# A two-layer decoder step: sample taps inside the channel steps, norm statistics two pairs behind, gate code two tiles ahead, half of the next values ahead of attention

**Profiler page.** How to read it: one execution, slowest core, us unless ns; L and a number is a source line. 1 busy time by engine, 2 the same in 40 slices (tenths; PEclk the granted TensorE clock), 3 DMA queues, 4 the chain that set the end, 5 groups by cost and what they waited for, 6 DMA issues and landing times.

```text
span 1029.5 us, 17657 instructions; the slowest of 8 cores (1018.8 to 1029.5 us)
## 1 busy us (share of the span) xinstructions
PE 930.0 (90%) x5600; PEld 503.0 (49%) x5654; DVE 538.9 (52%) x972; ACT 468.0 (45%) x956; POOL 215.5 (21%) x182
## 2 busy tenths in 40 slices
PE   2889999999899999999999989989879698999995
PEld 1455555555444444545544445445556365554442
DVE  3577656556436555555444344434323733257778
ACT  4573222222346655565464454442333133567454
POOL 0000000000112222221000000007445243049283
PEclk9999999999899999999999999989999899999998
DMA  7536987600213344333111111334778587763345
GB/s 185 128 116 108 169 143 123 114 11 1 82 35 120 126 131 136 125 123 114 41 45 42 44 42 42 80 93 138 173 178 194 135 172 208 166 194 111 143 157 207
DMA packets 60822, 120.83 MB, mean 117 GB/s; under 512 B 6622, under 2 KB 40447, under 8 KB 58653
## 3 DMA queue, kind: packets, MB, share of 16 engines
q1 hardware_dynamic: 50717, 75.47, 24.1%
q0 software_dynamic: 10016, 44.23, 21.4%
HBM read 108.32 MB, written 40.63 MB: 145 GB/s over the span
## 4 chain that ended last, share of the span: by engine, by line
PE 75%; ACT 10%; DVE 5%; issue 5%; DMA 3%; SPq 0%; ACTq 0%; DVEq 0%
PE ps L675 21%; PE ps L717 14%; PE ps L933 9%; PE ps L786 6%; PE ps L796 6%; PE ps L970 6%; PE ps L993 4%; DMA ud<-sb_uc 2%; DMA sb_xr<-x 1%; ACT L1174 1%; PE ps L947 1%; ACT sb_xn L1172 1%; ACT sb_om L1137 1%; DVE sb_scct L1640 1%; DVE sb_ystage L1625 1%
## 5 line engine op out<-in xcount | busy, mean ns | idle before, releaser
L675 PE MATMUL ps<-sb_hT,sb_Wsc 128*128 128x416 bf16 (+1 forms) x1280 | 230.0, 343 | 4.7 <-DVE sb_hT L1349 4.6
L717 PE MATMUL ps<-sb_rr,sb_hT 128*128 128x512 bf16 (+1 forms) x789 | 184.8, 386 | 1.6 <-issue 0.2
L675 PEld LDWEIGHTS ps<-sb_hT,sb_Wsc 128*128 128x128 bf16 x1280 | 126.7, 99 | 106.7 <-issue 11.8
L717 PEld LDWEIGHTS ps<-sb_rr,sb_hT 128*128 128x128 bf16 (+1 forms) x816 | 79.4, 99 | 92.7 <-issue 10.4
L933 PE MATMUL ps<-sb_hT,sb_rr 128*128 128x416 bf16 (+1 forms) x640 | 115.2, 342 | 9.3 <-DVE sb_uc L1616 9.3
L933 PEld LDWEIGHTS ps<-sb_hT,sb_rr 128*128 128x128 bf16 x640 | 63.1, 99 | 59.2 <-issue 12.2
L624 POOL TENSOR_TENSOR sb_Wcv<-sb_eye,sb_wtap 128x1280 bf16<-128x1280 f32 x32 | 74.6, 2375 | 51.2 <-DMA sb_wtap<-wtap 39.5
L1172 ACT ACTIVATE sb_xn<-sb_xt 128x1024 bf16<-128x1024 f32 x16 | 16.9, 1057 | 131.0 <-PE ps L809 104.8
L1616 DVE SCALAR_TENSOR_TENSOR sb_uc<-ps,sb_smalls,sb_sg 128x416 bf16<-128x416 f32 (+1 forms) x40 | 37.8, 947 | 67.6 <-ACT sb_sg L1275 67.6
L1275 ACT ACTIVATE sb_sg<-ps,sb_smalls 128x416 f32<-128x416 f32 (+1 forms) x40 | 24.2, 604 | 95.1 <-PE ps L933 95.0
L786 PE MATMUL ps<-sb_Wob,sb_yT 128*128 128x512 bf16 (+1 forms) x270 | 65.7, 386 | 0.1
(11 more groups left out here) (228 smaller groups left out, 1380.7 us busy)
## 6 DMA issues: line engine op xcount, KB each, us to landing
sb_xr<-x SPq DMA_DIRECT2D x16, 512.0 KB, 5.2
sb_xt<-x SPq DMA_DIRECT2D x16, 512.0 KB, 3.7
sb_s0r<-sgla POOLq DMA_DIRECT2D x32, 256.0 KB, 3.3
glas<-sb_s0r POOLq DMA_DIRECT2D x32, 256.0 KB, 3.3
x1d<-sb_xt SPq DMA_DIRECT2D x16, 512.0 KB, 2.8
sb_rr<-x1d SPq DMA_DIRECT2D x16, 512.0 KB, 5.5
yd<-sb_ystage SPq DMA_DIRECT2D x64, 128.0 KB, 3.1
sb_ybl<-yd SPq DMA_DIRECT2D x32, 256.0 KB, 4.6
```

The costliest lines, as they stand in the source:

```text
L675: mm = pe.matmul(bk(key)[:, :n], Wsc[c % 3][:, g, kc, :], hT[:, kc, 416 * b:416 * b + n], start=(kc == 0), stop=(kc == 7))
L717: mm = pe.matmul(bk((nm, t))[:nt(t), :], hT[:, kc, col0(t):col0(t) + nt(t)], WG[nm][:, kc, :], start=(kc == 0), stop=(kc == 7))
```

**Starting point.**

- time, median of 3 runs: 1030.55 us (1029.67 to 1032.94)
- profiled execution, its own time: 1030.73 us
- its span, slowest core (core 6): 1029.5 us; the other cores 1018.8 to 1025.3 us
- granted TensorE clock: 0.977 on core 6, 0.980 to 0.987 on the others
- PE / DVE / ACT / POOL busy, core 6: 930.0 / 538.9 / 468.0 / 215.5 us
- chain that ended last: PE 75%, ACT 10%, DVE 5%, issue 5%, DMA 3%

**Computes.**

```python
# layer 0, GLA half (4 heads, dk 128, dv 256)
q, k, v, g, a_low, ... = split(rmsnorm(x) @ w_in_a)
log_a = log_sigmoid(a_low @ w_gate_up + b_gate_up) / 16      # a_low: the gate code, 16 wide
b     = cumsum(log_a) in a block
S_t   = diag(a_t) S_{t-1} + k_t^T v_t ;  o_t = q_t S_t       # computed in blocks
o     = rmsnorm_per_head(o) * silu(g)
x     = x + concat([o, short_conv]) @ w_out_a
# layer 1, Conformer conv module
a, ag, z = split(rmsnorm(x) @ w_in_c + b_in_c)
u = a * sigmoid(ag)
y = causal_dwconv31(u) + b_dw       # prompt; a sample: 30 cached rows and its own u
y = silu(layernorm(y)) * silu(z)
x = x + y @ w_out_c + b_out_c ;  out = rmsnorm(x)
```

**Change tried.** There are four parts. (1) The sample taps run channel block by channel block: block c - 2 in the middle of step c (2 to 7) after piece 3, each with a reduction of its own, blocks 6 and 7 and the final sum at the end of steps 7 and 8. (2) `pe_stat` runs two pairs behind the convolution instead of one, with three `yst` buffers. (3) Gate code and gate projection of tile t + 2 (`a`, `la`) move from the start of tile t + 1 to the end of tile t; ScalarE takes its first part (`act_front1`) ahead of the norm of the tile before (`act_x1`). (4) The first half of the next tile's values (`v0`) moves ahead of `pe_o`. The order of the ring of banks follows. A 1 KB gap is put into the memory of the last stage.

```diff
-    yst = [sb("yst%d" % i, [128, 2, 512], BF16, esC1) for i in range(2)]
+    yst = [sb("yst%d" % i, [128, 2, 512], BF16, esC1) for i in range(3)]
...
+    sb("gap0", [128, 256], F32, esC2)
...
         for t in range(16):
             nx = t < 15
-            if nx:
-                pe_low(t + 1)
             pe_sc(t)
             if t >= 2:
                 pe_h1(t - 2)
-            if nx:
-                pe_la(t + 1)
...
+            if nx:
+                pe_proj(t + 1, "v0")
             pe_o(t)
             pe_ds(t, 0)
             if nx:
-                pe_proj(t + 1, "v0")
                 pe_b(t + 1)
...
             pe_omT(t)
+            if t < 14:
+                pe_low(t + 2)
             pe_out_y(t, 1)
             pe_out_o(t, 0)
+            if t < 14:
+                pe_la(t + 2)
             pe_out_o(t, 1)
...
             for g in range(4 * c - 4, 4 * c):
                 if g >= 0:
                     pe_conv(g)
-                if g > 0:
-                    pe_stat(g - 1)
+                if g > 1:
+                    pe_stat(g - 2)
...
         pe_z(0, 4)
+        pe_stat(30)
         pe_stat(31)
...
         for t in range(16):
             nx = t < 15
+            if nx:
+                act_front1(t + 1)
             if t > 0:
                 act_x1(t - 1)
             if t == 12:
                 act_x1(16)
             if nx:
-                act_front1(t + 1)
                 act_v(t + 1, 0)
...
-                    if g >= 2:
-                        act.wait_ge(S("pe_stat"), g - 1)
+                    if g >= 3:
+                        act.wait_ge(S("pe_stat"), g - 2)
...
             dve_omT(t)
+            if t < 14:
+                dve_low(t + 2)
             dve_out(t, 0)
...
-    def dve_taps_s():
-        dve.wait_ge(S("scct_in"), 16)
-        for c in range(8):
-            dve.tensor_tensor(out=scct[:, c], in0=scct[:, c], in1=...wdT[:, c, 0:30]..., op=ALU.mult)...
-        dve.wait_ge(S("dve_scct"), 8)
-        dve.tensor_reduce(out=yss[:]..., in_=scct[:]..., axis=mybir.AxisListType.X, op=ALU.add)...
+    def dve_taps_s(c):
+        if c == 0:
+            dve.wait_ge(S("scct_in"), 16)
+        dve.tensor_tensor(out=scct[:, c], in0=scct[:, c], in1=...wdT[:, c, 0:30]..., op=ALU.mult)...
+        dve.wait_ge(S("dve_scct"), c + 1)
+        dve.tensor_reduce(out=yss[:, c, :], in_=scct[:, c], axis=mybir.AxisListType.X, op=ALU.add)...
...
                 if c < 8:
                     dve_u(c, b)
+                if 2 <= c < 8 and b == 3:
+                    dve_taps_s(c - 2)
+                if c >= 7 and b == 4:
+                    dve_taps_s(c - 1)
+                if (c, b) == (8, 4):
+                    dve_sum_s()
...
             for g in range(4 * c - 4, 4 * c):
                 if g >= 0:
                     dve_yst(g)
-            if c == 4:
-                dve_taps_s()
-            if c == 7:
-                dve_sum_s()
```

More of the change, by code:

```diff
@@ L264, in build_nc @@
     for key in (("a", 16), ("la", 16), ("a", 0), ("la", 0), ("q", 16), ("k", 16), ("b", 0), ("bl", 0), ("q", 0), ("k", 0),
-                ("v0", 16), ("v1", 16), ("pt", 16), ("pt2", 16), ("tqk", 0), ("v0", 0), ("v1", 0), ("us", 0), ("us", 1), ("up", 0)):
+                ("v0", 16), ("v1", 16), ("pt", 16), ("pt2", 16), ("tqk", 0), ("v0", 0), ("v1", 0), ("a", 1), ("la", 1), ("us", 0), ("us", 1), ("up", 0)):
         r5(key)
@@ L268, in build_nc @@
         nx = t < 15
-        if nx:
-            r5(("a", t + 1))
         r5(("sc", t))
@@ L273, in build_nc @@
             r5(("h1", t - 2))
-        if nx:
-            r5(("la", t + 1))
         if t < 8:
@@ L287, in build_nc @@
             r5(("h1", 16))
+        if nx:
+            r5(("v0", t + 1))
         U.take(("o0", t), 5)
@@ L291, in build_nc @@
         if nx:
-            r5(("v0", t + 1))
             r5(("b", t + 1))
@@ L316, in build_nc @@
         r5(("omT", t))
+        if t < 14:
+            r5(("a", t + 2))
         r5(("out1", t))
+        if t < 14:
+            r5(("la", t + 2))
     for st in range(9):
@@ L858, in pe_P2 @@
         pe_proj(0, "v1")
+        pe_low(1)
+        pe_la(1)
         pe.wait_ge(S("dve_us"), 16)
@@ L957, in pe_stat @@
             for s in range(2):
-                mm = pe.matmul(bk("st%d" % i)[:, 0:256], phase[:], yst[g % 2][:, i, 256 * s:256 * s + 256], start=(g == 0 and s == 0), stop=(g == 31 and s == 1))
+                mm = pe.matmul(bk("st%d" % i)[:, 0:256], phase[:], yst[g % 3][:, i, 256 * s:256 * s + 256], start=(g == 0 and s == 0), stop=(g == 31 and s == 1))
             if g == 31:
@@ L1282, in act_C @@
                     act.wait_ge(*is_read(("cy", g)))
-                    if g >= 2:
-                        act.wait_ge(S("pe_stat"), g - 1)
+                    if g >= 3:
+                        act.wait_ge(S("pe_stat"), g - 2)
                     src = ystage[(c - 1) % 2][:, 2 * b:2 * b + 2, :].rearrange("k s n -> k (s n)")
-                    act.copy(out=yst[g % 2][:, 0, :], in_=src).then_inc(S("act_yst"), 1)
-                    act.activation(out=yst[g % 2][:, 1, :], in_=src, func=AF.Square).then_inc(S("act_yst"), 1)
+                    act.copy(out=yst[g % 3][:, 0, :], in_=src).then_inc(S("act_yst"), 1)
+                    act.activation(out=yst[g % 3][:, 1, :], in_=src, func=AF.Square).then_inc(S("act_yst"), 1)
         act.wait_ge(*is_full("sts"))
@@ L1540, in dve_P2 @@
         dve_tqk(0)
+        dve_low(1)
         for t in range(16):
@@ L1545, in dve_P2 @@
                 dve.tensor_copy(out=obsb[:], in_=bk("ob")[:, 0:128]).then_inc(*reads_out("ob"))
-            if nx:
-                dve_low(t + 1)
             dve_sc(t)
@@ L1634, in over_c @@
         return v.rearrange("p (o s) -> p o s", o=1).broadcast_to([128, 8, 16])
-    def dve_taps_s():
-        dve.wait_ge(S("scct_in"), 16)
-        for c in range(8):
-            dve.tensor_tensor(out=scct[:, c], in0=scct[:, c], in1=sm["wdT"][:, c, 0:30].rearrange("p (o j) -> p o j", o=1).broadcast_to([128, 16, 30]),
-                              op=ALU.mult).then_inc(S("dve_scct"), 1)
-        dve.wait_ge(S("dve_scct"), 8)
-        dve.tensor_reduce(out=yss[:].rearrange("p c s -> p (c s)"), in_=scct[:].rearrange("p c s j -> p (c s) j"), axis=mybir.AxisListType.X, op=ALU.add).then_inc(S("dve_yss"), 1)
+    def dve_taps_s(c):
+        if c == 0:
+            dve.wait_ge(S("scct_in"), 16)
+        dve.tensor_tensor(out=scct[:, c], in0=scct[:, c], in1=sm["wdT"][:, c, 0:30].rearrange("p (o j) -> p o j", o=1).broadcast_to([128, 16, 30]),
+                          op=ALU.mult).then_inc(S("dve_scct"), 1)
+        dve.wait_ge(S("dve_scct"), c + 1)
+        dve.tensor_reduce(out=yss[:, c, :], in_=scct[:, c], axis=mybir.AxisListType.X, op=ALU.add).then_inc(S("dve_yss"), 1)
     def dve_sum_s():
@@ L1648, in dve_sum_s @@
         dve.wait_ge(S("dve_ysw"), 1)
-        dve.wait_ge(S("dve_yss"), 1)
+        dve.wait_ge(S("dve_yss"), 8)
         dve.tensor_tensor(out=yss[:], in0=yss[:], in1=ysw[:], op=ALU.add).then_inc(S("dve_yss"), 1)
-        dve.wait_ge(S("dve_yss"), 2)
+        dve.wait_ge(S("dve_yss"), 9)
         dve.tensor_tensor(out=yss[:], in0=yss[:], in1=over_s(sm["bdw"]), op=ALU.add).then_inc(S("dve_yss"), 1)
-        dve.wait_ge(S("dve_yss"), 3)
+        dve.wait_ge(S("dve_yss"), 10)
         dve.tensor_copy(out=yss2[:, :, 0, :], in_=yss[:]).then_inc(S("dve_yss2"), 1)
```

**Forecast.** TensorE, busy in 930 of 1029.5 us, was taken to bound the changed stages; 13 (statistics) + 10 - 2 (attention) + 3 (taps) = 24 us gained gives 1006 us, with 995 to 1017 holding it 8 times in 10.

**After the run.** The kernel now needs 1.3% less time.

The changed kernel takes 1017.17 us (median of 4 runs) against 1030.11 us for the kernel before in the same session. The ratio is 0.9865, with a 95% interval of 0.9833 to 0.9898: 13.9 us less (10.5 to 17.2).

What follows compares the result with a forecast made beforehand.

Steps and rivals of the forecast that it cites:

- Statistics: Stage C: of 16.1 us in 16 TensorE waits for the copied and squared pair, 13 us counted as gone.
- Attention: Attention tiles: of TensorE's waits for gate code and its log, 10 us gone, 2 us back at ring banks.
- the forecast 8 us: Attention stage: the net gain forecast, 10 us of waits gone less 2 us coming back.
- Taps: Stage C, step 2: VectorE stands about 10 us for cached rows, TensorE 6 to 8 us; 3 us counted as saved.
- the old wait mostly returns as a new one: Stage C: the 8.7 us wait on the tap block mostly returns in step 2; 3 us counted as saved.
- the price of the taps: Stage C, step 2: TensorE's stall of 6 to 8 us while VectorE stands for the cached rows.

**Why the prediction had the direction right and the sum too large.**

The forecast was 1006 us from a gain of 24 us; measured were 1017.2 us and a gain of 13.9 us (10.5 to 17.2). Most of the gain is the attention order, which alone gave 8.9 us (5.4 to 12.3). The main cause of the shortfall: stage C's shorter steps no longer hide each step's trip through DRAM (its values are stored, loaded back permuted, and convolved in the next step), so most of the waits taken away there come back as waits for the permuted values. The statistics two pairs behind, done alone, gave a ratio of 0.9982 (0.9959 to 1.0004) although all 16 of their waits (16.1 us) were gone.

Such a trip in the kernel before (ud<-uc is the store, X<-ud the load back, Wcv the convolution; start, us, and in brackets the wait):

```profile
745.48 0.32 SPq L454 DMA_DIRECT2D ud<-sb_uc  x1
761.41 3.63 SPq L462 DMA_DIRECT2D sb_X<-ud  x8
768.73 1.25 PE L947 MATMUL ps<-sb_X,sb_Wcv 128*128 128x256 bf16 x10 [2.79 <-DMA sb_X<-ud]
```

And one in the changed kernel:

```profile
806.42 0.34 SPq L456 DMA_DIRECT2D ud<-sb_uc  x1
812.01 3.88 SPq L464 DMA_DIRECT2D sb_X<-ud  x8
829.40 2.29 PE L952 MATMUL ps<-sb_X,sb_Wcv 128*128 128x256 bf16 x10 [4.93 <-DMA sb_X<-ud]
```

- *Statistics: "I count 13 us of it as gone."* This is the step that failed. The waits did go, but the sum took their removal as time. In the kernel before, a step of stage C lasted 22.6 us (step 2 from 729.24 to 751.81). The trip shown took 23.3 us from store to convolution and had 20.5 us before TensorE stood, the one wait of 2.8 us. With the waits out, a step lasts 20.2 us; the trip shown of the changed kernel took 23.0 us and had 18.1. With the statistics alone, the waits for the permuted values rose to 8.6 to 13.7 us on the eight cores (0 to 2.8 before), and the stage's steps fell from 206.7 to 205.1 us only.
- *Attention: 10 us gone, 2 us back.* The mechanism holds: gate code and gate no longer hold TensorE. Back came 5.3 us, not 2, and not at a bank: in tiles 0 to 7 TensorE now reaches the samples' state products before VectorE has masked the keys. The attention stage is 5 us shorter on the median core (411.6 to 406.4), but 12 us on the slowest (417.8 to 405.4), whose clock had fallen three times in that stage before. The time is that of the slowest core, so the forecast 8 us came out (8.9 with the order alone); that the clock would give part of it stood nowhere in the prediction, and to that extent the size is luck.
- *Taps: the first piece comes before the cached rows; TensorE stands 6 to 8 us.* The stall is there, where it was put, and larger: 7.5 to 13.9 us on the eight cores, as the load was issued 14.6 us after the start of step 2 on the slowest core (10.9 in the kernel before) and landed in 13.1 us (11.1). The forecast that the old wait mostly returns as a new one held: with the taps back in one block and all else kept, the kernel took 1019.6 us, not told apart from 1017.2.
- *What the prediction took for the price of the taps is not the price.* With the first piece of the taps moved to step 3, the stall was gone and the time stayed at 1017.4 us (ratio 0.9832, 0.9769 to 0.9895). The waits for the permuted values rose to 15.0 to 21.1 us. So the stall mostly stood in for waits on DRAM that came without it.

What makes the trip long was shown in part. A store with no large transfer just ahead of it landed in 2.8 us; stores issued up to 5 us behind a transfer of about 2 MB took 10.5 to 19.7 us over all cores and kernels, whether SyncE or GpSimd had issued that transfer; the stores of steps 3 and 4, behind 1 MB of weights, took 5.3 to 13.9 us. In the kernel before, the store of step 5 was issued 0.2 us ahead of the output weights and landed in 4.3 us; with the first piece moved it was issued 0.6 us behind them and took 18.5 us. In the trip of the changed kernel shown above, that store was ahead of them again and took 5.6 us, but its load back, behind them, took the other 17.4 us. With two of the three such transfers moved out of the steps, the two waits behind them went, the steps took 188.9 us instead of 201.1 us, and the kernel 1010.4 us (ratio 0.9795, 0.9727 to 0.9864; this interval overlaps that of the kernel with the first piece moved alone, so the gain is shown for the stage and not for the whole time). The same move in the kernel before gave nothing (ratio 1.002, 0.9992 to 1.0047): only the shorter steps gain by a quicker trip. The Trainium skill (DMA: Bandwidth & Descriptors, section "Issuing engines are not separate DMA queues") states that the DMAs of all issuing engines run on the same 16 DMA engines and interleave; the trace agrees that they share, with 18.5 us for a store of SyncE behind a load of GpSimd, but shows little interleaving there: the load itself took 17.9 us. What the third transfer, the load of the cached rows, costs by itself was not tried, nor whether the kernel would reach the forecast 1006 us without it.

**What to carry to other kernels.**

A wait that ends last is only worth its length if no other chain through the same stage has less slack than that. Before counting a shorter step as gained, take the round trip that runs beside it (store, landing, load, first use), from the slowest of its repetitions, and set it against the new step's length. Where the slowest core sets the time, read each stage on that core too: the attention order took 5 us off the median core and 12 us off the one that counted. And look at what is issued just ahead of a transfer that something waits for: moving two bulk transfers by a hundred microseconds and more was worth about 12 us of the stage here in the short steps, and nothing in the long ones.

**What the runs showed of the hardware that was not expected.**

- A store of 512 KB took 2.8 us with no large transfer just ahead of it and 10.5 to 19.7 us up to 5 us behind a transfer of about 2 MB (18.5 to 19.1 us behind the load of the output weights). Issued 0.1 or 0.2 us ahead of that load, it took 2.9 to 5.6 us on 41 of 43 cores.
- A wait can cost more than its length: after the waits of 3.98, 4.93 and 13.89 us in the changed kernel's steps the next ten convolution matmuls took 2.29 us, where they otherwise take 1.26 us; the mean granted clock was 0.77 in the stretch of 820 to 835 us, which holds the second of them, and 1.00 in the 15 us before it and behind it. After the wait of 2.79 us in the kernel before, ten took 1.25 us.
- The same program ran at different clocks on the cores of one execution: in the kernel before, one core's granted clock was 0.91, 0.91 and 0.83 in three stretches of 20 us (part at 2.4 GHz, part at 1.2 GHz) in which the other seven had 1.00, and its attention stage took 417.8 us, theirs 411.4 to 411.8. Two of the falls came behind waits of TensorE of 2.9 and 3.4 us, which other cores had without a fall; why this core differs is open.
- The cores of one execution differ by what these waits cost them: the longest wait behind the cached rows was 7.5 us on one core and 13.9 us on another, and stage C's steps took 194 to 207 us, where the kernel before had 206 to 209.
